# Feed-forward gate and up projections: token parts side by side, 512-column matmuls for the rounded weights, halves of a bank added on VectorE

**Profiler page.** The page is one execution under the profiler, slowest core; times in us unless marked ns, Lnnn a source line. Parts: engine busy times, 40 slices in busy tenths (PEclk is TensorE's granted clock), DMA queues, the critical chain, the costliest instruction groups (busy, mean ns, idle before and its releaser), DMA issues.

```text
span 2195.1 us, 34712 instructions
## 1 busy us (share of the span) xinstructions
PE 2188.4 (100%) x14295; PEld 1978.1 (90%) x14295; DVE 1374.6 (63%) x1873; ACT 1000.1 (46%) x1328; POOL 359.0 (16%) x437
## 2 busy tenths in 40 slices
PE   9999999999999999999999999999999999999999
PEld 7898889988888878899999999899999999988887
DVE  6777557968575576677775546555555555554444
ACT  6446544253444446555544444454344333444443
POOL 6563999760000000000000000000000000000000
PEclk9999999999999999999999999999999999999999
DMA  8655556444465645554455556555555555555553
GB/s 274 196 168 176 181 172 189 145 154 153 154 212 198 214 156 171 171 182 145 157 189 173 192 173 194 190 186 182 189 190 179 185 191 183 182 190 192 178 190 129
DMA packets 276530, 396.63 MB, mean 181 GB/s; under 512 B 9399, under 2 KB 198162, under 8 KB 270896
## 3 DMA queue, kind: packets, MB, share of 16 engines
q1 hardware_dynamic: 272704, 384.52, 53.4%
q0 software_dynamic: 3648, 10.37, 1.8%
q10 hardware_dynamic: 64, 0.14, 0.0%
HBM read 392.91 MB, written 2.10 MB: 180 GB/s over the span
## 4 chain that ended last, share of the span: by engine, by line
PE 98%; DVE 1%; DMA 0%; ACT 0%; SPq 0%; issue 0%; DVEq 0%
PE ps L2285 32%; PE ps L2290 16%; PE ps L2275 15%; PE ps L2276 15%; PE ps L2359 11%; PE ps L2976 4%; PE ps L2568 1%; PE ps L2318 0%; PE ps L2515 0%; DMA raw<-w_in 0%; PE ps L2475 0%; PE ps L2791 0%; PE ps L2851 0%; PE ps L2811 0%; PE ps L2837 0%; PE ps L2724 0%
## 5 line engine op out<-in xcount | busy, mean ns | idle before, releaser
L1348 DVE TENSOR_TENSOR w_lo<-raw,w_hi 128x1024 fp32r<-128x1024 f32 x719 | 893.7, 1250 | 630.4 <-ACT w_hi L815 624.6
L815 ACT ACTIVATE w_hi<-raw 128x1024 fp32r<-128x1024 f32 x719 | 751.3, 1057 | 732.2 <-PE ps L2290 446.3
L2285 PE MATMUL ps<-hf_hi,w_hi 128*128 128x256 f32 x1408 | 339.4, 281 | 0.0
L2285 PE MATMUL ps<-hf_lo,w_hi 128*128 128x256 f32 x1408 | 339.1, 281 | 0.0
L2285 PEld LDWEIGHTS ps<-hf_lo,w_hi 128*128 128x128 f32 x1408 | 266.4, 189 | 0.1
L2285 PEld LDWEIGHTS ps<-hf_hi,w_hi 128*128 128x128 f32 x1408 | 265.8, 189 | 0.1
L2275 PE MATMUL ps<-w_hi,h_hi 128*128 128x512 f32 x572 | 232.9, 407 | 0.6 <-DVE h_lo L1403 0.6
L2285 PE MATMUL ps<-x1t,w_hi 128*128 128x256 f32 x1792 | 232.1, 282 | 0.0
L2276 PE MATMUL ps<-w_hi,h_lo 128*128 128x512 f32 x572 | 224.8, 393 | 0.0
L2285 PEld LDWEIGHTS ps<-x1t,w_hi 128*128 128x128 f32 x1792 | 218.5, 189 | 1.9 <-issue 1.4
L2290 PE MATMUL ps<-hf_hi,w_lo 128*128 128x256 f32 x1408 | 194.3, 281 | 0.0
(11 more groups left out here) (512 smaller groups left out, 3122.4 us busy)
## 6 DMA issues: line engine op xcount, KB each, us to landing
raw<-w_in SPq DMA_DIRECT2D x163, 1024.0 KB, 5.2
raw<-w_ffn_gate SPq DMA_DIRECT2D x44, 1024.0 KB, 5.1
raw<-w_ffn_up SPq DMA_DIRECT2D x44, 1024.0 KB, 5.1
raw<-w_ffn_down SPq DMA_DIRECT2D x44, 1024.0 KB, 4.9
raw<-w_out SPq DMA_DIRECT2D x32, 1024.0 KB, 5.1
raw<-w_branch SPq DMA_DIRECT2D x16, 1024.0 KB, 5.1
raw<-w_br_hyena SPq DMA_DIRECT2D x8, 1024.0 KB, 5.8
raw<-w_br_attn SPq DMA_DIRECT2D x8, 1024.0 KB, 5.8
```

The source lines that it names most:

```text
L815: act.activation(w_hi[:, h % 4, :, 0:width], raw[:, h // 2, 2 * (h % 2):2 * (h % 2) + 2, 0:width], ACT.Copy).then_inc(split_hi, 1)
L1348: dve.tensor_tensor(w_lo[:, h % 4, :, 0:width], raw[:, h // 2, 2 * (h % 2):2 * (h % 2) + 2, 0:width], w_hi[:, h % 4, :, 0:width].bitcast(F ...
L2285: pe.matmul(dsts[x], w_h, part, start=(k0 + e == 0 and i == 0), stop=False)
```

**Timings so far.**

| | before |
|---|---|
| time, median of 3 runs | 2197.28 us (2197.18 to 2197.95) |
| span of the profiled execution | 2195.1 us |
| TensorE matmul busy | 2188.4 us, 100% of the span |
| VectorE busy | 1374.6 us, 63% |
| ScalarE busy | 1000.1 us, 46% |
| chain that ended last | TensorE 98%, VectorE 1% |
| feed-forward matmuls (gate and up) | 3 x 1408, first start 1447.0 us, last start 1944.8 us |
| granted TensorE clock | 1.000 |

**Reference program.**

```python
h2 = rms_norm_2(x, ffn_norm_g)
return x + (jax.nn.silu(h2 @ w_ffn_gate) * (h2 @ w_ffn_up)) @ w_ffn_down
```

**Patch.** The two token parts are stored side by side for each block of 128 features: `hf[P, KT, 2, T]`. In the gate and up projections one matmul with rounded weights streams both parts, 512 columns, into a whole PSUM bank: columns 0 to 255 get rounded x rounded, columns 256 to 511 rounded weights x rest tokens. The rest weights still meet the rounded tokens in a 256-column matmul, added to the second half of the bank. A half chunk is 16 matmuls where it was 24. VectorE copies the first half of each of the four banks out, adds the second half to it, and then multiplies all four at once; TensorE's waits follow the adds. The loads and the splits of weights are as before.

```diff
-        hf_hi = at("hf_hi", [P, KT, T], F32R, f_at)
-        hf_lo = at("hf_lo", [P, KT, T], F32R, f_at + 17 * KB)
+        hf = at("hf", [P, KT, 2, T], F32R, f_at)
...
+        up = at("up", [P, 4, T], F32, d0 + 71 * KB)
...
             def scale_gate(n):
                 dve.wait_ge(half_done, 8 * (Q_FFN + 2 * n) + 8)
                 for x in range(4):
-                    ins = dve.tensor_tensor(gact[:, x, :], ps[FF_BANKS[0][x]][:, 0:T], rsb[:, 0:T], ALU.mult)
-                ins.then_inc(g_kept, 1)
+                    ins = dve.tensor_copy(gact[:, x, :], ps[FF_BANKS[0][x]][:, 0:T])
+                ins.then_inc(ff_sum, 1)
+                dve.wait_ge(ff_sum, 4 * n + 1)
+                for x in range(4):
+                    ins = dve.tensor_tensor(gact[:, x, :], ps[FF_BANKS[0][x]][:, T:W], gact[:, x, :], ALU.add)
+                ins.then_inc(ff_sum, 1)
+                dve.wait_ge(ff_sum, 4 * n + 2)
+                dve.tensor_tensor(gact[:, :, :], gact[:, :, :], rsb[:, 0:T].unsqueeze(1).broadcast_to([P, 4, T]),
+                                  ALU.mult).then_inc(g_kept, 1)
...
                 dve.wait_ge(g_prod, 2 * n + 2)
                 for x in range(4):
-                    ins = dve.tensor_tensor(hid[:, bass.ds(n * 4 + x, 1), :].rearrange("p k t -> p (k t)"),
-                                            ps[FF_BANKS[1][x]][:, 0:T], gact[:, x, :], ALU.mult)
-                ins.then_inc(hid_ready, 1)
+                    ins = dve.tensor_copy(up[:, x, :], ps[FF_BANKS[1][x]][:, 0:T])
+                ins.then_inc(ff_sum, 1)
+                dve.wait_ge(ff_sum, 4 * n + 3)
+                for x in range(4):
+                    ins = dve.tensor_tensor(up[:, x, :], ps[FF_BANKS[1][x]][:, T:W], up[:, x, :], ALU.add)
+                ins.then_inc(ff_sum, 1)
+                dve.wait_ge(ff_sum, 4 * n + 4)
+                dve.tensor_tensor(hid[:, bass.ds(n * 4, 4), :], up[:, :, :], gact[:, :, :], ALU.mult).then_inc(hid_ready, 1)
                 dve.wait_ge(hid_ready, n + 1)
...
-            def ht_moving(k):
-                return hf_hi[:, k, :], hf_lo[:, k, :]
+            def wide_tile(q, h, k0, banks):
+
+                pe.wait_ge(split_hi, 8 * q + h + 1)
+                for e in range(4):
+                    for x in range(2):
+                        w_h = w_hi[:, h % 4, e // 2, (e % 2) * T + x * P:(e % 2) * T + (x + 1) * P]
+                        pe.matmul(ps[banks[x]][:, :], w_h, hf[:, k0 + e, :, :].rearrange("p s t -> p (s t)"),
+                                  start=(k0 + e == 0), stop=False)
+                pe.wait_ge(split_lo, 8 * q + h + 1)
+                for e in range(4):
+                    for x in range(2):
+                        w_l = w_lo[:, h % 4, e // 2, (e % 2) * T + x * P:(e % 2) * T + (x + 1) * P]
+                        ins = pe.matmul(ps[banks[x]][:, T:W], w_l, hf[:, k0 + e, 0, :], start=False,
+                                        stop=(k0 + e == KT - 1))
+                ins.then_inc(half_done, 1)
...
-                    by_tile(q, h, 8 * (h // 4) + 4 * (h % 2), ht_moving,
-                            [ps[banks[2 * (h // 2 % 2) + x]][:, 0:T] for x in range(2)], KT - 1)
+                    wide_tile(q, h, 8 * (h // 4) + 4 * (h % 2), [banks[2 * (h // 2 % 2) + x] for x in range(2)])
...
-                    pe.wait_ge(g_kept, n)
+                    pe.wait_ge(ff_sum, 4 * n - 2)
                     chunk_ff(q, FF_BANKS[0])
                 if not first:
-                    pe.wait_ge(hid_ready, n)
+                    pe.wait_ge(ff_sum, 4 * n)
```

More of the change, by code:

```diff
@@ L407, in hybrid_layers @@
         g_sig = sem("g_sig")
+        ff_sum = sem("ff_sum")
         g_kept = sem("g_kept")
@@ L553, in part @@
                     return [x1t[:, w // 2, i, 2 * (w % 2):2 * (w % 2) + 2, :] for i in range(2)]
-                return [x[:, 2 * w:2 * w + 2, :] for x in (hf_hi, hf_lo)]
+                return [hf[:, 2 * w:2 * w + 2, i, :] for i in range(2)]
             return part
@@ L2415, in merged_tile @@
                 cols = slice(i * P, (i + 1) * P)
-                return hf_hi[:, k, cols], hf_lo[:, k, cols]
+                return hf[:, k, 0, cols], hf[:, k, 1, cols]
             def warm(n, cols=W):
```

**Forecast.** The prediction took TensorE to bound the feed-forward stage, with VectorE about half busy and ahead of it. Its sum was 2197.3 - 3 (wide matmuls) + 1.6 (one wait) = 2195.9 us, range 2190 to 2200.

**Effect.** New time over old: 0.995, so faster.

The kernel after takes 2186.10 us (median of 4 runs, 2185.66 to 2186.79), the kernel before 2197.23 us: 11.1 us or 0.5% less, ratio 0.995 with a 95% interval of 0.9938 to 0.9961. The span of the profiled execution went from 2195.1 to 2184.3 us.

The account below looks back on a forecast made before the run.

Parts of the forecast that it names:

- a pair of 256-column matmuls costs 2 x 117.7 ns and the wide one 233.3: Gate and up projections: one 512-column matmul replaces each pair, saving 2 ns; 3 us over 8 pairs and 176 half chunks.
- nothing outside gate and up moves but a stop: Rest of the kernel: the sum holds only the 3 us saving and one TensorE wait of 1.6 us, nothing for down projection.
- the last VectorE block: Near the down projection's start: copies, adds and multiply take 4.1 us, so TensorE waits about 1.6 us, once.
- VectorE's work elsewhere hides in its lead: Other feed-forward blocks: VectorE runs ahead of TensorE by more than the 2.8 us each block adds, so no cost.
- The forecast's slower case: VectorE's lead is smaller than read; 2.8 us at each of 22 blocks reaches TensorE: 62 us, 2259 us; slower 0.16.

**Why the prediction was wrong.**

**Main cause.** Each of the 176 half chunks of the gate and up projections is 24 matmuls of 256 columns before and 8 of 512 ("wide") and 8 of 256 ("narrow") after; a down part is twelve of 512. TensorE runs the same stream of weight loads and 256-column matmuls at one of two steady steps from start to start, 113.3 or 117.8 ns, and keeps to it for hundreds of microseconds. The float32 matmul that spreads the row scale, at the start of the first up chunk, throws it into the slow one. The kernel before stays there to the end: 2.83 us instead of 2.72 for each of 166 half chunks, 2.80 instead of 2.75 for 87 down parts, 22 us in all. With this one matmul left out (the scale filled with ones) the kernel before takes 2174.4 us instead of 2197.0. With it kept and TensorE stopped once for 3.8 us, 3 us behind it, the median is 2180.8 instead of 2197.4, though one of the ten runs took 2202.4. The kernel after falls into the same slow step, but its mix of eight wide and eight narrow matmuls is out of it by the third half chunk. That escape is what the change gains. Its own work makes the quick half chunk longer, 2.77 us for 2.72: with the row-scale matmul left out of both kernels the changed one is 10.9 us slower, 2185.4 against 2174.4.

**That a pair of 256-column matmuls costs 2 x 117.7 ns and the wide one 233.3, so that the gate and up projections save 2 ns a pair, 3 us in all: this step failed. They saved 8.8 us.** The prices were read correctly, from the last half chunk and the first down part, but both were prices of the slow step, taken for prices of the shape. The trace of before held the counterexample in the half chunks from 1460 to 1472 us, 2.72 us each. In the kernel after the wide ones do take 233 ns, and against slow pairs they save 0.02 us a half chunk, about as forecast. The larger part is in the eight narrow ones that were thought untouched, 0.91 us for 0.94. Half chunks save 2.827 - 2.773 = 0.054 us, three times the 8 x 0.0021 = 0.017 of the estimate; the last 166 of them take 469.2 us in the trace before and 460.4 after, 8.8 us less. The Trainium skill's page "TensorE: Matmul & The Clock Gate", in "Back-to-back issue gap", states a gap of N / 2.4 + 2.5 ns for one matmul of N columns by itself with a warm clock; by an estimate from it that is 109 ns for 256 columns and 216 for 512. No stretch here is that quick: 113 or 118 and 229 or 233 ns with a weight load for each, and the measurement decides.

**That nothing outside gate and up moves but a stop, a term put at nothing for the down projection: this step failed too.** The down parts inherited the slow step before and do not after: 2.80 us against 2.75, 87 x 0.053 = 4.6 us.

**That the last VectorE block, 4.1 us of copies, adds and a multiply, stops TensorE once for about 1.6 us: right.** The block took 4.1 us, the stop 1.47.

**That VectorE's work elsewhere hides in its lead: right.** The forecast's slower case, 2259 us if VectorE's added work reached TensorE in every block, did not come about: half chunks in the middle of the stage take 2.77 us one like the other, and TensorE is busy for all of the 100 us from 1600 on.

The sum then closes: -8.8 in gate and up, -4.6 in down, +1.5 for the stop, +0.6 ahead of the stage and +0.4 in the first ten half chunks make -10.9 us, the span 10.8.

**What stays open.** What in TensorE keeps the rhythm is not known from these runs, nor what about the row-scale matmul sets the slow one. It is a plain float32 matmul, but that alone is not enough: of the attention's groups of such matmuls in the same trace, the first, at 953 us, left the quick step as it was and the second, at 963, was followed by the slow one. Two stops ended the slow one: 1.4 us with the granted clock at 1.00 (the changed kernel with its wide matmuls split in two again: 233 ns for a 512-column matmul of the down projection ahead of it, 229 behind), and 3.8 us with a stretch at half clock behind. A stop is not the only way out: in the kernel before the slow step also ended at 1038 us behind short matmuls against the identity and at 1356 us at the start of a stretch of 512-column matmuls, and did not end at 1945 us at the start of another, the down projection. Sixteen idle wide matmuls in two groups of eight did not end it, and cost their own 3.8 us. Why eight wide and eight narrow in turn do end it was not isolated. In the changed kernel with the wide matmuls split in two, layout and bank halves alone left the half chunks at 2.83 us. The slow step ahead of the feed-forward stage, which both kernels have, was left alone: 2904 matmuls of 256 columns between 963 and 1356 us at 117.8 ns instead of 113.3 would be 13 us, an estimate.

**What to carry to other kernels.**

A price per matmul read in one stretch is a price of that stretch: before a sum is built on it, compare the step between starts of the same shape everywhere in the trace, above all on both sides of an odd matmul or a stop. Here busy share and granted clock both read 100% on either side of a 4% difference. When an edit to TensorE's stream gains, test the smallest disturbance (one stop, one matmul left out) before the gain is put down to the edit; here a single wait in the kernel before beat the whole change by 5 us in the median, though not in every run.

**What the hardware showed that was not expected.**

- Two steady steps of one instruction stream at a granted clock of 1.00: 113.3 and 117.8 ns for 256 columns, about 229 and 233.3 ns for 512, each with a new weight load.
- The state can outlive a change of stage and of shape: it was entered behind one float32 matmul at 1472 us and still held at 2191 us, 233.3 ns for 512 columns. Ahead of that, the slow step of 1061 to 1356 us did end within eight 512-column matmuls, without a stop.
- A stop of 3.8 us was followed by 3.3 us at half the granted clock, 213 ns for 256 columns; a stop of 1.4 us was not, and the slow step ended with it all the same.
